# Expert rows added by the scatter onto x in DRAM, instead of loaded back and added on VectorE

## The edit

The scatter gets an add. ScalarE stores the five tiles of x to DRAM (`summed_rows`) during `tail`, the last two behind the loads of the gate rows; the first scatter waits for these stores. Each scatter then adds its rows onto the stored x, with one place for a token, and each waits until the one before it has landed (they could be two at a time). At the end of a layer x itself is loaded back, 512 KB a tile, so that VectorE's two adds for each tile are gone, as are the second table of rows and half of the product that filled it. In the seam between the layers the scaling of x goes from ScalarE to VectorE. The router's two exponentials on ScalarE are issued ahead of the loads of the gate rows.

```diff
 # SyncE
-            def expert_rows(l, t):
-                sp.dma_start(YB[t], rows[t]).then_inc(sig("tile_in", t), 16)
+            def summed_rows(l, t):
+                sp.dma_start(X[:, t, :], y_tiles[t]).then_inc(sig("tile_in", t), 16)
...
 # GpSimd: scatter
                     if before is not None:
-                        pool.wait_ge(scattered[par], before)
+                        pool.wait_ge(scattered, before)
...
                     pool.indirect_dma_start(y_dram, bass.IndirectOffsetOnAxis(SI[par][:, :], 0), YR[par], None,
-                                            bounds_check=4 * TOK - 1, oob_is_err=False).then_inc(scattered[par], 16)
+                                            bounds_check=2 * TOK - 1, oob_is_err=False, compute_op=ALU.add).then_inc(scattered, 16)
...
-                pool.wait_ge(sig("routed"), l + 1)
+                pool.wait_ge(sig("x_stored"), 16 * NT * (l + 1))
                 scatter(0, 0, None)
                 gather(3, 1, 2)
-                scatter(1, 1, None)
+                scatter(1, 1, 16)
                 with nc.Fori(1, PAIRS - 1, engines=(POOL,)) as it:
                     for par in range(2):
                         b = 2 * it + par
                         gather(b + 2, par, b + 1)
-                        scatter(b, par, 16 * it)
+                        scatter(b, par, 32 * it + 16 * par)
...
 # ScalarE: tail
+                def kept(t):
+                    act.dma_start(y_tiles[t], X[:, t, :]).then_inc(sig("x_stored"), 16)
...
                     turned(t)
-
+                    if 0 < t < NT - 1:
+                        kept(t - 1)
+
+                stored(NT - 1)
+                act.wait_ge(sig("router_z"), 2 * l + 1)
+                act.activation(scr(RT + 0, 20), scr(RT + 0, 20), ACT.Exp).then_inc(sig("router_exp"), 1)
+                act.wait_ge(sig("router_z"), 2 * l + 2)
+                act.activation(scr(RT + 20, 5), scr(RT + 20, 5), ACT.Exp).then_inc(sig("router_exp"), 1)
...
-                stored(NT - 1)
-                act.wait_ge(sig("router_z"), 2 * l + 1)
-                act.activation(scr(RT + 0, 20), scr(RT + 0, 20), ACT.Exp).then_inc(sig("router_exp"), 1)
-                act.wait_ge(sig("router_z"), 2 * l + 2)
-                act.activation(scr(RT + 20, 5), scr(RT + 20, 5), ACT.Exp).then_inc(sig("router_exp"), 1)
+                for t in (NT - 2, NT - 1):
+                    kept(t)
...
 # VectorE: layer ends
-            def combine(l, t, halves=(0, 1)):
-                if 0 in halves:
-                    dve.wait_ge(sig("tile_in", t), 16 * (l + 2))
-                    link(tt(X[:, t, :], X[:, t, :], YB[t][:, 0:D], ALU.add))
-                if 1 in halves:
-                    tt(X[:, t, :], X[:, t, :], YB[t][:, D:], ALU.add).then_inc(sig("combined", l), 1)
...
+            def scaled(t):
+                inverse_root(t)
+                ts(XN[:, t, :], X[:, t, :], rstd[:, t:t + 1], None, ALU.mult).then_inc(sig("normed", 1), 1)
...
-            for t in range(NT):
-                combine(1, t)
-
             dve.wait_ge(sig("final_gain"), 16)
...
 # TensorE: the product behind the tables
-                    ins = mm(p[:, 768:768 + 2 * NBLK].rearrange("p (s b) -> p s b", s=2), POSH[:, i, :], VAL[:, 1:3, i, :], start=(i == 0), stop=(i == 9))
+                    ins = mm(p[:, 768:768 + NBLK], POSH[:, i, :], VAL[:, 1, i, :], start=(i == 0), stop=(i == 9))
```

More of the change, by code:

```diff
@@ L67, in shape_constants @@
                             np.arange(NBLK), np.arange(OVER), np.array(SEQ_OF), np.array([t - i for i, t in enumerate(TWICE_AT)])]).astype(np.float32)
-    rows = np.zeros((128, 2, 2, NT), np.float32)
+    rows = np.zeros((128, 2, NT), np.float32)
     tok = np.arange(NT)[None] * 128 + np.arange(128)[:, None]
-    for k in range(2):
-        rows[:, 0, k] = 2 * tok - NOROW
-        rows[:, 1, k] = 2 * (2 * tok + k) - NOROW
+    rows[:, :] = (2 * tok - NOROW)[:, None]
     half = NOROW + (np.arange(128, dtype=np.float32)[:, None] >= CAP)
@@ L102, in build @@
             o += w
-        ROWN = sb("row_numbers", 21)
-        ROWS = ROWN[:, 0:20].rearrange("p (s k t) -> p s k t", s=2, k=2)
-        HALFROW = ROWN[:, 20:21]
+        ROWN = sb("row_numbers", 11)
+        ROWS = ROWN[:, 0:10]
+        HALFROW = ROWN[:, 10:11]
         P1 = sb("params_1", 32)
@@ L132, in build @@
         WT1, WT2 = small[:, 90:95], small[:, 95:100]
-        IDX = sb("row_index_table", 2 * NBLK, i32)
+        IDX = sb("row_index_table", NBLK + 2, i32)
         NBK = sb("further_blocks", 1 + 3 * -(-OVER // 3), i32)
-        NSC = sb("scatter_counts", 2, i32)
+        NSC = sb("scatter_counts", 1, i32)
         GI = [sb(f"gather_rows_{i}", 1, i32) for i in range(2)]
@@ L218, in build @@
         POSH = scr(POSH_AT, 20 * CAP).rearrange("p (a c) -> p a c", a=10)
-        VAL = scr(POSH_AT + 20 * CAP, 30 * NBLK).rearrange("p (s a b) -> p s a b", s=3, a=10)
+        VAL = scr(POSH_AT + 20 * CAP, 20 * NBLK).rearrange("p (s a b) -> p s a b", s=2, a=10)
         FAR_AT = POSH_AT + 20 * CAP + 40 * NBLK
         assert FAR_AT + OVER + NE * (MORE + 1) <= THIRD + SLOT
-        EQ = scr(POSH_AT + 20 * CAP + 30 * NBLK, 10 * NBLK).rearrange("p (a b) -> p a b", a=10)
-        rows_flat = [ROWS[:, s].rearrange("p k t -> p (k t)") for s in range(2)]
+        EQ = scr(POSH_AT + 20 * CAP + 20 * NBLK, 10 * NBLK).rearrange("p (a b) -> p a b", a=10)
         RT = 14848
@@ L230, in build @@
         BLKN = scr(RT + 25 + NT * 36, 10)
-        YB = [scr(2 * D * i, 2 * D) for i in range(NT)]
         GF = SQ[:, 516:516 + D]
@@ L241, in build @@
         mod_dram = nc.dram_tensor("modulation_rows", [2, 2, 6 * D], f32, kind="Internal").ap()
-        y_dram = nc.dram_tensor("expert_rows", [4 * TOK, D // 2], f32, kind="Internal").ap()
+        y_dram = nc.dram_tensor("summed_rows", [2 * TOK, D // 2], f32, kind="Internal").ap()
+        y_tiles = y_dram.rearrange("(t p two) d -> t p (two d)", p=128, two=2)
         h2_whole = h2_dram.rearrange("(r two) d -> r (two d)", two=2)
@@ L452, in _ @@
             sp.dma_start(X[:, 4, :], a["x_prompt"][0]).then_inc(sig("tile_in", 4), 16)
-            rows = y_dram.rearrange("(t p four) d -> t p (four d)", p=128, four=4)
-            def expert_rows(l, t):
-                sp.dma_start(YB[t], rows[t]).then_inc(sig("tile_in", t), 16)
+            def summed_rows(l, t):
+                sp.dma_start(X[:, t, :], y_tiles[t]).then_inc(sig("tile_in", t), 16)
             for l in range(2):
@@ L463, in _ @@
                         for t in range(NT):
-                            expert_rows(0, t)
+                            summed_rows(0, t)
                     if before == "expert":
@@ L543, in _ @@
                     expert(pos, pos % 3, done_with(pos - 3))
-                sp.wait_ge(sig("routed"), l + 1)
+                sp.wait_ge(sig("scatters_counted"), l + 1)
                 nb = sp.value_load(NBK[0:1, 0:1], min_val=0, max_val=OVER)
@@ L556, in _ @@
                             sp.dma_start(gate_slot(3 * st + 2), down_page(e)).then_inc(sig("more_down", l, st), 16)
[L557 to L560, removed]
+                total = sp.value_load(NSC[0:1, 0:1], min_val=16 * NSTAT, max_val=16 * (NSTAT + OVER))
+                sp.wait_ge(sig("scattered", l), total)
             for t in range(NT):
-                expert_rows(1, t)
+                summed_rows(1, t)
         @block.gpsimd
@@ L645, in _ @@
                 if l == 1:
-                    pool.wait_ge(sig("combined", 0), NT)
+                    pool.wait_ge(sig("tile_in", NT - 1), 32)
                     pool.memset(GW[:, 3072:4096], 0.0).then_inc(sig("starts_zero"), 1)
@@ L656, in _ @@
                     scaled_router(1)
-                pool.wait_ge(sig("block_of_pair"), 2 * (l + 1))
-                pool.tensor_tensor(VAL[:, 1], EQ, rows_flat[1].unsqueeze(2).broadcast_to([128, 10, NBLK]), ALU.mult).then_inc(sig("row_values"), 1)
                 after(pool, "table", l)
@@ L662, in _ @@
                 gathered = [sig("gathered", l, i) for i in range(2)]
-                scattered = [sig("scattered", l, i) for i in range(2)]
+                scattered = sig("scattered", l)
                 def gather(b, par, turns):
@@ L675, in scatter @@
                     if before is not None:
-                        pool.wait_ge(scattered[par], before)
+                        pool.wait_ge(scattered, before)
                     pool.sem_inc(sig("scatter_issued"), 1)
-                    pool.tensor_copy(SI[par][:, :], IDX[:, bass.ds(b + NBLK, 1)]).then_inc(sig("scatter_rows_set", l), 1)
+                    pool.tensor_copy(SI[par][:, :], IDX[:, bass.ds(b, 1)]).then_inc(sig("scatter_rows_set", l), 1)
                     pool.wait_ge(sig("scatter_rows_set", l), b + 1)
@@ L701, in _ @@
                     gather(NSTAT, 0, NSTAT - 1)
-                scatter(NSTAT - 2, 0, 16 * (PAIRS - 1))
+                scatter(NSTAT - 2, 0, 16 * (NSTAT - 2))
                 with pool.If(nb > 1):
```

(51 more changed lines are left out.)

## The computation

```python
def run_trunk(x, cond, p, rope, ctx_k, ctx_v):
    for i in range(DEPTH):                                   # DEPTH = 2
        h = rmsnorm(x, p['g_norm1'][i]) * (1 + sc1) + sh1
        ...                                                  # m: attention/convolution or pooling mixer
        x = x + g1 * m
        h = rmsnorm(x, p['g_norm2'][i]) * (1 + sc2) + sh2
        y = hmoe(h, ...)        # sum over 2 experts of weight * (silu(h @ w_g[e]) * (h @ w_u[e])) @ w_d[e]
        x = x + g2 * y
    return rmsnorm(x, p['g_final']), new_k, new_v
```

## The kernel as it stood

| what | value |
|---|---|
| runs | 1820.04, 1825.13, 1819.36 us; median 1820.04 |
| profiled execution | 1817.86 us, span in the trace 1815.6 us |
| TensorE busy | 1559.9 us, 86% of the span |
| VectorE, ScalarE, GpSimd busy | 616.6, 249.2, 247.2 us |
| transfers | 534.12 MB, mean 294 GB/s; 420 GB/s from 500 to 850 us |
| chain that ended last | TensorE 53%, DMA 17%, VectorE 4% |
| issue to landing, median | scatter 6.7 us, gather 6.9 us, 1 MB of expert rows 9.4 us |

### One profiled run, no edit

The page is one execution under the profiler, slowest core; times in us unless marked ns, Lnnn a source line. Parts: engine busy times, 40 slices in busy tenths (PEclk is TensorE's granted clock), DMA queues, the critical chain, the costliest instruction groups (busy, mean ns, idle before and its releaser), DMA issues.

```text
span 1815.6 us, 19429 instructions
## 1 busy us (share of the span) xinstructions
PE 1559.9 (86%) x6780; PEld 727.6 (40%) x6780; DVE 616.6 (34%) x1194; ACT 249.2 (14%) x497; POOL 247.2 (14%) x376
## 2 busy tenths in 40 slices
PE   4999896689898989898984799999898989898982
PEld 2445444545533333333332344545433333333330
DVE  2499546733622112122123220323521212211214
ACT  2111035521100000000002111011000000000001
POOL 0024020000121211211110001000112111121110
PEclk9999999989999999999997899999999999999996
DMA  9753423032599999999995653253699999999984
GB/s 343 270 186 140 156 77 151 24 151 81 190 420 419 419 420 420 420 420 420 421 408 225 216 191 135 93 232 131 258 420 420 419 419 418 419 420 420 419 364 191
DMA packets 115566, 534.12 MB, mean 294 GB/s; under 512 B 15581, under 2 KB 16406, under 8 KB 65066
## 3 DMA queue, kind: packets, MB, share of 16 engines
q1 hardware_dynamic: 92944, 493.45, 67.6%
q0 software_dynamic: 12032, 21.08, 3.1%
q10 hardware_dynamic: 10522, 18.64, 2.9%
HBM read 522.55 MB, written 27.33 MB: 303 GB/s over the span
## 4 chain that ended last, share of the span: by engine, by line
PE 53%; DMA 17%; DVE 4%; issue 3%; ACT 2%; SPq 1%; ACTq 0%; POOLq 0%; DVEq 0%
PE psum_pair_B L1756 22%; DMA scratch<-w_up 15%; PE psum_pair_C L1774 10%; PE psum_pair_C L1696 4%; PE psum_pair_B L1656 4%; PE psum_pair_D L1696 4%; PE psum_pair_A L1656 3%; PE psum_pair_D L1763 1%; DVE scratch L1341 1%; DMA weight_ring<-w_ada 1%; ACT scratch L874 1%; SPq L489 1%; PE psum_pair_C L1597 1%; PE psum_pair_C L1670 1%; PE psum_pair_D L1689 1%
## 5 line engine op out<-in xcount | busy, mean ns | idle before, releaser
L1756 PE MATMUL psum_pair_B<-weight_ring,gates_by_token 128*64 128x512 f32 x1408 | 322.9, 612 | 36.6 <-DMA weight_ring<-w_up 26.0
L1756 PEld LDWEIGHTS psum_pair_B<-weight_ring,gates_by_token 128*64 128x64 f32 x1408 | 119.0, 141 | 234.5 <-issue 234.5
L1341 DVE TENSOR_TENSOR scratch<-psum_pair_B,scratch 128x256 f32<-128x256 f32 x72 | 30.6, 425 | 534.7 <-ACT scratch L874 534.7
L1756 PE MATMUL psum_pair_B<-scratch,gates_by_token 128*64 128x512 f32 x896 | 199.6, 597 | 13.2 <-DMA scratch<-w_up 13.2
L1774 PE MATMUL psum_pair_C<-weight_ring,scratch 128*64 128x512 f32 x704 | 160.8, 597 | 24.9 <-issue 22.5
L682 POOL DMA_INDIRECT expert_rows<-scratch,scatter_rows x72 | 73.4, 1020 | 743.2 <-DVE scratch L1353 743.2
L1656 PE MATMUL psum_pair_A<-scratch,weight_ring 128*128 128x128 f32 (+1 forms) x512 | 143.5, 439 | 4.4 <-DVE scratch L1392 2.8
L874 ACT ACTIVATE scratch<-psum_pair_B 128x256 f32<-128x256 f32 x72 | 27.6, 383 | 866.2 <-PE psum_pair_B L1756 866.2
L1656 PE MATMUL psum_pair_B<-scratch,weight_ring 128*128 128x128 f32 (+1 forms) x512 | 142.2, 436 | 0.0
L1756 PEld LDWEIGHTS psum_pair_B<-scratch,gates_by_token 128*64 128x64 f32 x896 | 76.6, 138 | 132.2 <-issue 132.2
L1435 DVE SCALAR_TENSOR_TENSOR weight_ring<-weight_ring,params 128x655 f32<-128x655 f32 x120 | 117.2, 976 | 5.0 <-DVE gates_by_token L1083 0.9
(11 more groups left out here) (359 smaller groups left out, 1483.2 us busy)
## 6 DMA issues: line engine op xcount, KB each, us to landing
weight_ring<-w_gate SPq DMA_DIRECT2D x44, 2048.0 KB, 29.4
weight_ring<-w_up SPq DMA_DIRECT2D x44, 2048.0 KB, 33.7
weight_ring<-w_down SPq DMA_DIRECT2D x44, 2048.0 KB, 34.2
weight_ring<-w_ada SPq DMA_DIRECT2D x24, 2048.0 KB, 8.9
scratch<-w_up SPq DMA_DIRECT2D x20, 2048.0 KB, 28.3
scratch<-w_down SPq DMA_DIRECT2D x20, 2048.0 KB, 28.1
scratch<-w_gate SPq DMA_DIRECT2D x20, 2048.0 KB, 22.6
weight_ring<-w_in_e SPq DMA_DIRECT2D x5, 2048.0 KB, 13.2
```

Source lines behind the costliest of these rows:

```text
L1341: tt(HID[par], PB[B_][:, 512 * par + 256:512 * par + 512], SIL[par], ALU.mult).then_inc(sig("hidden", l), 1)
L1756: ins = mm(PB[B_][CAP * q:CAP * (q + 1), 512 * par:512 * par + 512].rearrange("p (u n) -> p u n", u=2), XGT[par][:, at:at + CAP], w[:, :, ...
```

## Forecast, written ahead of the run

Transfers were taken to bound the kernel between the routings and the layer ends, a serial chain at the ends. 24 + 2 - 19 gave 7 us slower, taken as 5: 1825 us, between 1800 and 1843.

## On the chip

The kernel now needs 0.52% more time.

The changed kernel takes 1828.84 us (median; 1822.15 to 1836.91) against 1818.9 us for the kernel before (1813.7 to 1825.13), 20 runs of each: the ratio is 1.0052, 95% interval 1.0039 to 1.0066, so about 9.5 us slower.

A forecast was written before the change was run, and what follows sets the result against it.

The forecast's parts named there:

- a gain at the layer ends: Seam and kernel end: about 7 us and 10 us less without VectorE's adds and with halved loads; 19 us together with routing.
- a loss in the expert stretches: Saturated transfers in both layers: adding reads the stored row too, doubling the rows' packet time; 24 us over two layers.
- The main cause: Scatters in the saturated stretch: adding means reading the stored row as well, doubling 12 us of packets a layer.
- slack in the weight stream: Over the whole sum: part of the stream has slack, so 5 us slower was taken instead of 7.
- The gain at the seam and at the end: Between the layers about 7 us less, at the kernel's end about 10 us less, from smaller loads and no VectorE adds.
- slower last landing: Last scatter of each layer: 1 us more for its landing if adding also reads the stored row.
- The sequence of scatters: Expert blocks: scatters one after the other still fit in a block.
- the stores of x: Five stores a layer, in a stretch where transfers are idle, so nearly free.
- The routing step: Each routing: half of a small product and some small steps fall away, 1 us less a layer.
- The rival that the forecast named: Scatters: the engine hides the read of the stored row, 24 us vanish, end near 1803 us; chance of faster 0.36.

## Looking back

### Why the prediction was right

The forecast was 1825 us, a little slower, as the difference of a gain at the layer ends and a loss in the expert stretches (from a layer's first gate-up product to its last expert row); 1828.8 us came. The mechanism was right. That the sum came so close is partly luck, since its terms missed in both directions. Point by point:

- **The main cause: the add costs transfer time where the transfers are full.** The forecast took the rows' packet time from the profile before, assumed that an added row takes its packets twice, and got 12 us for each layer. With the add alone left out of the changed kernel the expert stretches were 14.8 and 13.5 us shorter and the kernel took 1799.25 us instead of 1828.84. The forecast's reason, that the stored row has to be read as well as written, fits the sizes: with rows cut to 1 KB for comparison, writing the second KB of each row lengthened a stretch by 7.4 us, adding it by 15.5. The Trainium skill says of the reduction in a ring collective, in "Collectives: The Full Stack", section "The bandwidth ceiling: the fold count and why AG ≠ RS ≠ AR", that it needs two source reads for each write and so runs at about half the rate of a copy; the 15.5 against 7.4 us agree, though that case is another one and no row of the profile shows the reading by itself.
- **The size of that term was close, in part by luck.** The forecast put 24 us on both layers. By the packets of the traces the add took 16.2 us of the engines in each layer, 32.4 together: the second reading that was assumed, and 4.6 us a layer that were not, since added rows do not share packets as written ones do. Of that, 28.3 us reached the stretches. Against the kernel before they grew by 24.9 us only, 12.8 and 12.1, because the changed kernel without the add already had stretches 3.4 us shorter than the old one's; why was not looked into. The forecast then took 2 us off its sum for slack in the weight stream; the stretches grew by more than the 24 us, not less. In layer 0 the 12.8 us were about half waits of TensorE for weights, 6.2 us, and half slower products, 5.8 us (granted clock 0.97 over the stretch instead of 0.99).
- **The gain at the seam and at the end was forecast a little too small.** About 7 and 10 us were forecast for dropping VectorE's adds and halving the loads, less 1 us each for a slower last landing; 8.45 and 10.05 us were measured from the last ready row on, with the slower landing (3.79 instead of 2.73 us at the seam, 4.78 instead of 4.12 at the end) already in it. That is 18.5 us in place of 15.
- **The sequence of scatters was free, as forecast, and the stores of x nearly so.** The old kernel with its scatters put in sequence took 1.0003 times as long. The stores were not taken out alone, so their price is not shown; with them and the sequence kept and only the add left out, the changed kernel was 1% faster than the old one.
- **The routing step was wrong.** The forecast gave 1 us a layer for half a product and fewer small steps. The time from VectorE's last add of the mixer to the first gate-up product grew instead, from 32.95 to 34.03 us in layer 0; layer 1 lost 1.1 us as well, so 2.2 us of loss stand in place of 2 us of gain. In layer 0 the product of half the width took 4.35 us in the changed kernel, with a granted clock of 0.50 all through, the lower of the two levels (1.2 GHz); the whole product took 3.41 us in the old kernel, with 0.69, because the clock rose while it ran. The stretch at the lower clock lasted 10.24 us after and 6.83 us before, in both layers. It began before this product, so the product did not bring the clock down; why the clock rose later was not tried.
- **The rival that the forecast named,** an engine that hides the reading of the stored row, would have ended near 1803 us. The kernel without the add, 1799.25 us, shows what that would have been worth.

### What to carry to other kernels

An add in a transfer is not free: where the transfer engines are full, price an added row of 2 KB as a little over twice a written one (here 180 ns against half of a packet of 164 ns), from the packet time in the profile, and set that against the loads and VectorE adds that it saves. Here 18.5 us saved at two short serial ends were paid with 24.9 us in the long stretches between them. Where the add is wanted all the same, the bytes of the rows are the lever: one KB less in each added row shortened a stretch by 15.5 us.

### What the runs showed of the hardware

- The profile's byte counts do not show what an adding scatter costs: over a whole execution the row queue held 21.10 MB in 4.9% of the engines' time with the add and 21.08 MB in 3.1% without. Full engines that move less, 390 instead of 401 GB/s over a stretch, are the sign.
- An added row was a packet of its own, 180 ns for 2 KB and 103 ns for 1 KB; written rows shared packets of 4 KB, two of 2 KB in about 164 ns. The packets of the row queue rose from 12032 to 16640 with the add.
- GpSimd's issue of a scatter took 1.60 us with the add and 1.02 without, also with half rows; here it cost nothing that shows, since GpSimd had 4.6 us of slack in a block on average.
- A product with half the columns took longer than the whole one, 4.35 against 3.41 us, because it ran wholly at a granted clock of 0.50 and the other at 0.69 on average.
